# The low-rank products ahead of the RWKV stage, reordered on four engines

## The chip, the cores and the metric

One core of a Trainium2 chip runs the whole program. The metric is the device time of one execution in microseconds (us). TensorE multiplies, VectorE, ScalarE and GpSimd work element by element, and SyncE issues the transfers; in the profile they are PE (PEld for its weight loads), DVE, ACT, POOL and SP. Matrix products land in PSUM, eight banks named `ps`.

## The reference, cut to what matters

One step of a two-layer decoder: an even layer with RWKV-7 time mixing beside mLSTM, an odd layer with retention, each with an MLP, for 512 prompt tokens and 8 sample tokens (520 columns). The change lies in the RWKV mixing of the even layer, between its projections and its recurrence:

```
r, k, v, wd, ad, gd = split(ua_s)
w_log = -softplus(-(w0 + tanh(wd) @ w2)) - 0.5          # decay, 64 -> 512
decay = exp(-exp(w_log))
a = sigmoid(a0 + ad @ a2)                               # rate, 64 -> 512
g = sigmoid(gd) @ g2                                    # gate, 128 -> 512
kk = k * rw_kk;  kk = kk / max(norm(kk per head), 1e-12)
k = k * (1 + (a - 1) * ka)
y, S = recurrence(S, r, decay, k, v, -kk, kk * a)
bonus = sum(r * k * rk per head) * v
out = (head_norm(y) * ln + bonus) * g
```

Eight heads of 64 make 512 channels: four tiles of 128 channels (index `j`), each 520 columns wide.

## The kernel before, in words

Each engine has a list of instructions of its own, written out by hand, and waits on named counters. Only the order within an engine and these counters set when something runs.

The projections end with the sample part of mLSTM. Behind it stands the lora stage, which the change touches: `pe_tiles`, `act_tiles` and `dve_tiles` from the place where the tiles are done, and the head of `pool_rwkv`. TensorE takes twelve products `k` (L1776 to L1786): four of the decay with the weights' rows 0 to 63, four of the rate with rows 64 to 127, four of the gate with all 128 rows. A product has two halves of 260 columns, and each of these is two records in the trace. Products alternate between banks 0, 1 and banks 2, 3, and product `k` waits until ScalarE has read product `k-2`. Between products 5 and 9 TensorE spreads the inverse key norms over the channels (L1795), one burst for each `j`, into banks 4 to 7.

ScalarE (L1731 to L1740) takes the sigmoid of each decay, for each rate a sigmoid (L1733) and the key factor (L1737), and copies the gates. VectorE accumulates the decays (four scans for each `j`, L1681), and for each `j` normalises the keys (L1685), multiplies them by the factor (L1689) and forms the removal vector (L1690). GpSimd makes the bonus input from L1689's result in two operations for each `j` (L727, L730).

Then comes the recurrence, in two halves `h` of four heads and four chunks `g` of 128 tokens. `in_rounds` interleaves the halves. For the first chunk ScalarE needs two exponentials (L654, L657), and VectorE forms four factors (L554 to L560); then TensorE takes the first products (L767, L768) and the bonus sum (L771), and a long chain of small products follows (L746, L787 and others). TensorE's entry to the first products waits for the twelfth output of ScalarE, the last gate copy. The second half's exponentials stand behind the first half's copy L663 on ScalarE. After the recurrence the state of the sample tokens is loaded, and all later work follows.

Of the kernel before, what the change touches and what calls it, by code (L numbers as in the profile page):

```python
# [26 lines left out]
ALU = mybir.AluOpType  # L27
ACT = mybir.ActivationFunctionType

P = 128  # L30
# [178 lines left out]
def program(nc, stop=None, **dram):  # L209

    with ExitStack() as ctx:
# [240 lines left out]
        omka, rn, rn32 = r0.take(4), r0.take(32), r0.take(P)  # L452
        nsum, nvar = r0.take(32), r0.take(32)
# [41 lines left out]
        s_kp, s_bin = sem("keys_mixed"), sem("bonus_input_ready")  # L495
# [148 lines left out]

        def act_rwkv(act):
            a = nc.scalar

            def half(h):
# [3 lines left out]
                def decays(g):  # L652
                    cum = sig[:, 2 * h:2 * h + 2, L * g:L * g + L]
                    a.activation(b.pp[g % 2], by_sub(cum), ACT.Exp, scale=-C0).then_inc(*ready_a[h].step("p"))  # L654
                    if g:
                        act.wait_ge(*ready_d[h].at("kt", g - 1))
                    a.activation(b.qq, cum, ACT.Exp, scale=C0).then_inc(*ready_a[h].step("q"))  # L657
                decays(0)
                for g in range(NG):
# [48 lines left out]
            act.wait_ge(s_one, 5)  # L708
            act.wait_ge(s_cum, 4 * NG)
            in_rounds(half)  # L710

        def pool_rwkv(pool):
# [12 lines left out]
            for j in range(4):  # L725
                pool.wait_ge(s_kp, j + 1)
                nc.gpsimd.tensor_tensor(bon_all[:, j, :], ua[:, j, 1:TP + 1], ua[:, 4 + j, 1:TP + 1],  # L727
                                        ALU.mult).then_inc(s_bin, 1)
                pool.wait_ge(s_bin, 2 * j + 1)
                nc.gpsimd.tensor_scalar(bon_all[:, j, :], bon_all[:, j, :], V("rk", j), None,  # L730
                                        ALU.mult).then_inc(s_bin, 1)
            in_rounds(half)

        def pe_rwkv(pe):
            def half(h):
# [18 lines left out]
                for g in range(NG):  # L754
# [15 lines left out]
                    pe.wait_ge(s_bin, 4 * h + 4)  # L770
# [871 lines left out]
        def dve_tiles(dve):  # L1642
# [34 lines left out]
            for j in range(4):  # L1677
                dve.wait_ge(s_lc, j + 1)
                for g in range(NG):
                    at = sig[:, j, L * g:L * g + L]  # L1680
                    v.tensor_tensor_scan(at, C("reset"), at, 0.0, ALU.mult, ALU.add).then_inc(s_cum, 1)  # L1681
            for j in range(4):
                k_ = ua[:, 4 + j, 1:TP + 1]
                dve.wait_ge(s_kn, j + 1)
                v.scalar_tensor_tensor(kkr[:, j, :], k_, V("kk", j), ps[:, 4 + j, :], ALU.mult,  # L1685
# [4 lines left out]
                v.tensor_tensor(aa[:, j, 0:TP], aa[:, j, 0:TP], kkr[:, j, :], ALU.mult).then_inc(*keyed.step("kka"))  # L1690

# [27 lines left out]
        def act_tiles(act):  # L1719
# [6 lines left out]
            for k in range(12):  # L1726
                act.wait_ge(s_lp, k + 1)
                src = ps[:, 2 * (k % 2):2 * (k % 2) + 2, 0:HALF]
                j = k % 4
                if k < 4:  # L1730
                    a.activation(two(sig[:, j, :]), src, ACT.Sigmoid, bias=V("w0", j)).then_inc(s_lc, 1)  # L1731
                elif k < 8:
                    a.activation(two(aa[:, j, :]), src, ACT.Sigmoid, bias=V("a0", j)).then_inc(s_lc, 1)  # L1733
                    if j == 2:
                        act.wait_ge(s_shf, NA + 1)
                    act.wait_ge(s_lc, k + 1)
                    a.activation(factor[j][:, 0:TP], aa[:, j, 0:TP], ACT.Identity, scale=V("ka", j),  # L1737
                                 bias=omka[:, j:j + 1]).then_inc(s_tb, 1)
                else:
                    a.activation(two(gg[:, j, :]), src, ACT.Copy).then_inc(s_lc, 1)  # L1740
            act.wait_ge(s_out, MIXER_STORES)
            act.wait_ge(s_cso, 16)

        def pe_tiles(pe):
# [31 lines left out]
            for k in range(12):  # L1776
                j = k % 4
                if k == 0:
                    pe.wait_ge(s_rt, 1)
                if k >= 2:  # L1780
                    pe.wait_ge(s_lc, k - 1)
                w = (V("w2a2", j * P, P)[0:64] if k < 4 else V("w2a2", j * P, P)[64:P] if k < 8 else V("g2", j * P, P))
                for hf in range(2):
                    cols = slice(1 + hf * HALF, 1 + hf * HALF + HALF)
                    x = ua[0:64, 12, cols] if k < 4 else ua[64:P, 12, cols] if k < 8 else ua[:, 13, cols]
                    mm = pe.matmul(ps[:, 2 * (k % 2) + hf, 0:HALF], w, x, start=True, stop=True)  # L1786
                mm.then_inc(s_lp, 1)
                if k == 5:
                    pe.wait_ge(*nd2.at("out"))
                if 5 <= k < 9:  # L1790
                    i = k - 5
                    for g in range(NG):
                        for par in range(2):
                            n = (NG * g + i) * 2 + par
                            mm = pe.matmul(ps[SUB * par:SUB * par + SUB, 4 + i, g * P:g * P + P],  # L1795
                                           C("ident")[0:32, n:n + 1].to_broadcast([32, SUB]), rn32[0:32, :],
                                           start=True, stop=True)
                    mm.then_inc(s_kn, 1)
# [993 lines left out]
```

## Time and profile before

| | us |
|---|---|
| median of 3 runs | 2063.67 (2063.45 to 2065.5) |
| the profiled execution, its own time | 2059.21 |
| its span, first to last instruction | 2057.4 |
| PE busy in the span | 1927.8 (94%) |
| DVE, ACT, POOL busy | 962.7, 661.7, 71.4 |
| TensorE's mean granted clock | 0.956 |

Times in the trace count from the start of the span. The profiled execution took 1.8 us outside the span. A busy share is a mean over all stages; the stage of the change covers about 1.6% of the span.

### The profile page before, as it was taken

To read this page: it belongs to the slowest core of one execution; us is meant where nothing else is said; L and a number is where in the kernel's file an instruction comes from. 1 tells how busy PE (TensorE), PEld (TensorE's weight loads), DVE (VectorE), ACT (ScalarE), POOL (GpSimd) and SP (SyncE) were. 2 spreads that over 40 slices of the span, in tenths; PEclk is the share of its full clock that TensorE was granted. 3 is DMA by queue.
4 is the path that set the end of the run, shared out by engine and by line. 5 is a ranking of instruction groups with operands and counts; after the bars stand their busy time and mean duration, and the time that the engine had idled before them with its cause. 6 is when DMAs were issued, how large, how long until landed. Compare 5 with 4: busy or idle time off the path is not lost.

```text
span 2057.4 us, 39793 instructions
## 1 busy us (share of the span) xinstructions
PE 1927.8 (94%) x16927; PEld 1789.6 (87%) x16927; DVE 962.7 (47%) x1497; ACT 661.7 (32%) x910; POOL 71.4 (3%) x70
## 2 busy tenths in 40 slices
PE   7999898996889999999999989999999899999999
PEld 6988876884569999999899966667999799999988
DVE  5655644566125422432556555556631742244244
ACT  4332313332024322332341133345322432233222
POOL 0000002000010000001000000000001000000100
PEclk9999966997699999999999999999999999999999
DMA  5331110002212232333133335444232133333321
GB/s 192 95 113 42 39 44 2 3 4 74 105 62 70 89 90 90 91 93 112 51 120 94 90 116 193 186 184 156 92 92 82 62 92 92 92 93 91 88 97 63
DMA packets 44758, 186.88 MB, mean 91 GB/s; under 512 B 5480, under 2 KB 5992, under 8 KB 39272
## 3 DMA queue, kind: packets, MB, share of 16 engines
q1 hardware_dynamic: 44648, 185.27, 27.6%
q8 instruction: 87, 1.43, 0.3%
q14 instruction: 23, 0.19, 0.0%
HBM read 160.48 MB, written 24.77 MB: 90 GB/s over the span
## 4 chain that ended last, share of the span: by engine, by line
PE 86%; DVE 8%; ACT 2%; issue 2%; DMA 0%; DVEq 0%; SPq 0%; ACTq 0%; POOL 0%; POOLq 0%
PE ps L2218 53%; PE ps L2104 7%; PE ps L1761 3%; PE ps L335 3%; PE ps L746 3%; PE ps L2169 1%; DVE h_a L1992 1%; PE ps L2375 1%; PE ps L2179 1%; PE ps L2163 1%; PE ps L1786 1%; PE ps L353 1%; DVE free L425 1%; ACT w_high L2205 1%; PE ps L2159 1%
## 5 line engine op out<-in xcount | busy, mean ns | idle before, releaser
L2209 DVE TENSOR_TENSOR w_low<-slot,w_high 128x1024 fp32r<-128x1024 f32 x240 | 293.7, 1224 | 493.0 <-ACT w_high L2205 492.8
L2205 ACT ACTIVATE w_high<-slot 128x1024 fp32r<-128x1024 f32 x240 | 254.3, 1060 | 742.4 <-PE ps L2218 687.0
L2218 PE MATMUL ps<-x_high,w_high 128*128 128x260 f32 x1616 | 330.5, 286 | 6.4 <-issue 4.8
L2218 PE MATMUL ps<-x_high,w_low 128*128 128x260 f32 x1616 | 325.8, 283 | 0.0
L2218 PE MATMUL ps<-x_low,w_high 128*128 128x260 f32 x1616 | 325.6, 283 | 0.0
L2218 PE MATMUL ps<-hidden_high,w_high 128*128 128x260 f32 x1536 | 310.8, 283 | 0.1
L2218 PE MATMUL ps<-hidden_high,w_low 128*128 128x260 f32 x1536 | 309.5, 283 | 0.0
L2218 PE MATMUL ps<-hidden_low,w_high 128*128 128x260 f32 x1536 | 309.0, 283 | 0.0
L2218 PEld LDWEIGHTS ps<-x_high,w_high 128*128 128x128 f32 x1616 | 251.4, 189 | 9.2 <-issue 7.6
L2218 PEld LDWEIGHTS ps<-x_high,w_low 128*128 128x128 f32 x1616 | 249.5, 189 | 0.0
L2218 PEld LDWEIGHTS ps<-x_low,w_high 128*128 128x128 f32 x1616 | 249.1, 189 | 0.0
L2218 PEld LDWEIGHTS ps<-hidden_high,w_high 128*128 128x128 f32 x1536 | 237.3, 188 | 1.0 <-DVE hidden_low L416 0.5
L2218 PEld LDWEIGHTS ps<-hidden_high,w_low 128*128 128x128 f32 x1536 | 236.8, 188 | 0.0
L2218 PEld LDWEIGHTS ps<-hidden_low,w_high 128*128 128x128 f32 x1536 | 236.3, 188 | 0.0
L2342 DVE SCALAR_TENSOR_TENSOR free<-ps,rb 128x520 f32<-128x520 f32 x64 | 44.8, 700 | 161.6 <-PE ps L2218 160.8
L2104 PE MATMUL ps<-x_high,w_high 128*128 128x260 f32 x448 | 107.0, 320 | 0.0
L2104 PEld LDWEIGHTS ps<-x_high,w_high 128*128 128x128 f32 x448 | 72.9, 191 | 28.1 <-issue 25.6
L2104 PE MATMUL ps<-x_low,w_high 128*128 128x260 f32 x448 | 90.8, 284 | 0.0
L2104 PE MATMUL ps<-x_high,w_low 128*128 128x260 f32 x448 | 90.7, 284 | 0.0
L2104 PEld LDWEIGHTS ps<-x_high,w_low 128*128 128x128 f32 x448 | 69.8, 190 | 0.0
L2104 PEld LDWEIGHTS ps<-x_low,w_high 128*128 128x128 f32 x448 | 69.8, 190 | 0.0
L353 PE MATMUL ps<-big,con 128*128 128x260 f32 x128 | 39.0, 448 | 29.2 <-ACT big L387 29.2
(554 smaller groups left out, 2514.3 us busy)
## 6 DMA issues: line engine op xcount, KB each, us to landing
slot<-in_w SPq DMA_DIRECT2D x240, 512.0 KB, 3.8
h_a<-in_rst SPq DMA_DIRECT2D x16, 1024.0 KB, 4.9
out_rst_o<-h_a SPq DMA_DIRECT2D x16, 1024.0 KB, 3.9
slot<-in_w SPq DMA_DIRECT2D x2, 2048.0 KB, 8.6
h_a<-in_x SPq DMA_DIRECT2D x4, 520.0 KB, 5.3
h_a<-in_x SPq DMA_DIRECT2D x1, 2080.0 KB, 8.0
out_y<-h_a SPq DMA_DIRECT2D x8, 260.0 KB
con<-in_con SPq DMA_DIRECT2D x1, 2062.0 KB, 15.5
```

The source lines that it names most:

```text
L335: mm = pe.matmul(ps[:, 2 * par + hf, 0:HALF], slot[s][:, at:at + P], rhs(kt, hf), start=(kt == 0), stop=(kt == nk - 1))
L353: mm = pe.matmul(ps[:, 4 + hf, 0:HALF], C("mean_d"), hid[:, 24 + kt, hf * HALF:(hf + 1) * HALF], start=(kt == 0), stop=(kt == KD - 1))
L425: nc.vector.scalar_tensor_tensor(tmp[0], out[:, kt, :], V("norm_g", gain * 8 + kt), rb, ALU.mult, ALU.mult).then_inc(s_res, 1)
L746: mm = pe.matmul(ps[sub_rows[c], b_, off + k.start:off + k.stop], lhs(par, j)[sub_rows[c]], rhs(par, j)[sub_rows[c]], start=start, stop=stop)
L1761: mm = pe.matmul(ps[:, hf, 0:HALF], w[(NB1 + m) % 2][:, at], y(kt, hf), start=(kt == 0 and n == 0), stop=(kt == KD - 1 and n == 2))
L1786: mm = pe.matmul(ps[:, 2 * (k % 2) + hf, 0:HALF], w, x, start=True, stop=True)
L1992: v.scalar_tensor_tensor(r, ps[:, B_S + j % 2, :], ks[:, 2 * h + g % 2, 4 * (g // 2) + j:4 * (g // 2) + j + 1], r, ALU.mult, ALU.add).then ...
L2104: mm = pe.matmul(ps[:, 2 * par + hf, 0:HALF], w[m % 2][:, at], y(kt, hf), start=(kt == 0 and w is wh and lo == 0), stop=(kt == 7 and w is wl))
L2205: nc.scalar.activation(wh[c % 2], raw[c % 4], ACT.Copy).then_inc(s_wh, 1)
L2209: nc.vector.tensor_tensor(wl[c % 2], raw[c % 4], wh[c % 2].bitcast(F32), ALU.subtract).then_inc(s_wl, 1)
L2218: mm = pe.matmul(ps[:, 2 * par + hf, 0:HALF], w[c % 2][:, at], y(kt, hf), start=(start and kt == 0 and w is wh and y is x), stop=(stop and ...
L2342: v.scalar_tensor_tensor(two(tmp[m % 2]), bank(m % 2), 0.0, two(rb), ALU.max, ALU.mult).then_inc(s_bank, 1)
```

## The change

TensorE takes the decay and the rate of one `j` together, half by half, so that rows 0 to 63 and rows 64 to 127 alternate; a `j` has four banks. All four bursts of the key norms follow, in banks 0 to 3, and behind them the four gate products. ScalarE runs a sigmoid on one column of a spare tile as soon as the sample part of mLSTM allows, takes decay, rate and factor for each `j`, then the first exponentials of both halves, and then the gate copies. VectorE makes the bonus input for `j` = 2 and 3 itself, in one operation; GpSimd keeps `j` = 0 and 1.

```diff
@@ act_rwkv
+        def act_decays(act, h, g):
+            b = halves_of_heads[h]
+            cum = sig[:, 2 * h:2 * h + 2, L * g:L * g + L]
+            nc.scalar.activation(b.pp[g % 2], by_sub(cum), ACT.Exp, scale=-C0).then_inc(*ready_a[h].step("p"))
+            if g:
+                act.wait_ge(*ready_d[h].at("kt", g - 1))
+            nc.scalar.activation(b.qq, cum, ACT.Exp, scale=C0).then_inc(*ready_a[h].step("q"))
...
-                decays(0)
...
-                        decays(g + 1)
+                        act_decays(act, h, g + 1)
...
-            act.wait_ge(s_one, 5)
-            act.wait_ge(s_cum, 4 * NG)
@@ pool_rwkv, pe_rwkv
-            for j in range(4):
+            for j in range(2):
...
-                    pe.wait_ge(s_bin, 4 * h + 4)
+                    pe.wait_ge(*((s_bind, 2) if h else (s_bin, 4)))
@@ dve_tiles
+                if j >= 2:
+                    dve.wait_ge(s_kp, j + 1)
+                    v.scalar_tensor_tensor(bon_all[:, j, :], ua[:, j, 1:TP + 1], V("rk", j), k_, ALU.mult,
+                                           ALU.mult).then_inc(s_bind, 1)
@@ act_tiles
+            act.wait_ge(*nd2.at("rinv"))
+            a.activation(sdummy, sdummy, ACT.Sigmoid)
+            for j in range(4):
+                act.wait_ge(s_lp, 2 * j + 1)
+                a.activation(two(sig[:, j, :]), pair(j, 0), ACT.Sigmoid, bias=V("w0", j)).then_inc(s_lc, 1)
+                act.wait_ge(s_lp, 2 * j + 2)
+                a.activation(two(aa[:, j, :]), pair(j, 1), ACT.Sigmoid, bias=V("a0", j)).then_inc(s_lc, 1)
...
             act.wait_ge(s_cso, 16)
+            act.wait_ge(s_kn, 4)
+            act.wait_ge(s_cum, 4 * NG)
+            for h in range(2):
+                act_decays(act, h, 0)
+            for j in range(4):
+                act.wait_ge(s_lp, 8 + j + 1)
+                a.activation(two(gg[:, j, :]), ps[:, 4 + 2 * (j % 2):6 + 2 * (j % 2), 0:HALF],
+                             ACT.Copy).then_inc(s_lc, 1)
@@ pe_tiles
+                for hf in range(2):
+                    for n, r in enumerate([slice(0, 64), slice(64, P)]):
+                        mm = pe.matmul(ps[:, 4 * (j % 2) + 2 * n + hf, 0:HALF], w[r], ua[r, 12, cols(hf)],
+                                       start=True, stop=True)
+                        if hf == 1:
+                            mm.then_inc(s_lp, 1)
+            pe.wait_ge(s_lc, 6)
```

On TensorE, before, the key norms (L1795) stand between rate and gate products (L1786), and each product has a wait:

```order
L1786 MATMUL ps<-big,vec 128x260 [waits lora_outputs]
L1786 MATMUL ps<-big,vec 128x260
L1795 MATMUL ps<-h_a,con 64x128 [waits mlstm1_dve]
L1795 MATMUL ps<-h_a,con 64x128 x7
L1786 MATMUL ps<-big,vec 128x260 [waits lora_outputs]
L1786 MATMUL ps<-big,vec 128x260
L1795 MATMUL ps<-h_a,con 64x128 x8
```

After, from the first product on (L1796 decay and rate, L1805 key norms, L1812 gate):

```order
L1796 MATMUL ps<-big,vec 128x260 [waits bank_free,rms_ready,keys_squared,lora_inputs]
L1796 MATMUL ps<-big,vec 128x260 x3
L1796 MATMUL ps<-big,vec 128x260 [waits mlstm1_dve]
L1796 MATMUL ps<-big,vec 128x260 x3
L1796 MATMUL ps<-big,vec 128x260 [waits lora_outputs]
L1796 MATMUL ps<-big,vec 128x260 x3
L1796 MATMUL ps<-big,vec 128x260 [waits lora_outputs]
L1796 MATMUL ps<-big,vec 128x260 x3
L1805 MATMUL ps<-h_a,con 64x128 [waits lora_outputs]
L1805 MATMUL ps<-h_a,con 64x128 x31
L1812 MATMUL ps<-big,vec 128x260 [waits lora_outputs]
L1812 MATMUL ps<-big,vec 128x260
```

Four products of a `j` now stand behind one wait, and the key norms stand in one run behind all of them and ahead of the gate.

On ScalarE, before, from the last factor on, the gate copies (L1740) stand ahead of the first half's exponentials, and the second half's behind L663:

```order
L1737 ACTIVATE free<-xg,h_a,vec 128x512 [waits lora_outputs]
L1740 ACTIVATE xg<-ps 128x520 [waits lora_products] x4
L654 ACT_TABLE_LOAD [waits ones_ready,decays_cumulated,mlstm_sample_state_stored]
L654 ACTIVATE h_a<-spare 128x4x64 [waits stored]
L657 ACTIVATE h_a<-spare 128x256
L663 ACTIVATE h_b<-ps 128x512 [waits rwkv_half0_dve]
L654 ACTIVATE h_b<-spare 128x4x64
L657 ACTIVATE big<-spare 128x256
```

After, at the same place (L1741 is the factor, L649 and L652 the exponentials, L1751 the gate copy, L665 the former L663):

```order
L1741 ACTIVATE free<-xg,h_a,vec 128x512 [waits lora_outputs]
L649 ACT_TABLE_LOAD [waits key_norms_spread,decays_cumulated,mlstm_sample_state_stored]
L649 ACTIVATE h_a<-spare 128x4x64 [waits stored]
L652 ACTIVATE h_a<-spare 128x256
L649 ACTIVATE h_b<-spare 128x4x64
L652 ACTIVATE big<-spare 128x256
L1751 ACTIVATE xg<-ps 128x520 [waits lora_products] x4
L665 ACTIVATE h_b<-ps 128x512 [waits rwkv_half0_dve]
```

The exponentials have moved ahead of the gate copies, and they wait for all four key norm bursts.

On VectorE, after, the keys of `j` = 2 and 3, with the bonus input L1693 as the new operation in each turn, and the first half's factors (L555, formerly L554) behind them:

```order
L1690 TENSOR_TENSOR xg<-xg,pjw 128x512
L1693 SCALAR_TENSOR_TENSOR slot<-big,vec 128x512 [waits keys_mixed]
L1685 SCALAR_TENSOR_TENSOR pjw<-big,vec,ps 128x512 [waits key_norms_spread]
L1689 TENSOR_TENSOR big<-big,free 128x512 [waits key_factor_ready,keys_normalised]
L1690 TENSOR_TENSOR xg<-xg,pjw 128x512
L1693 SCALAR_TENSOR_TENSOR slot<-big,vec 128x512 [waits keys_mixed]
L639 MEMSET h_a 128x128 [waits mlstm_sample_state_stored,stored]
L639 MEMSET h_a 128x128
L641 MEMSET h_a 128x4 x2
L641 MEMSET h_b 128x4
L641 MEMSET big 128x4
L555 SCALAR_TENSOR_TENSOR h_a<-pjw,h_a 128x256 [waits chunk_decays_half0,keys_normalised,ones_ready]
```

Two operations of 512 columns have come onto VectorE between the key norms and the first chunk; GpSimd has lost four.

## Rows read from the trace of the kernel before

**Rows 1.** The page, chain that ended last: shares of the span by engine.

```profile
PE 86%; DVE 8%; ACT 2%; issue 2%; DMA 0%; DVEq 0%; SPq 0%; ACTq 0%; POOL 0%; POOLq 0%
```

**Rows 2.** The chain of waits from 305 to 346 us: start, duration, engine and line.

```profile
305.33 1.28 ACT L1731
...
307.37 6.71 PE ps L1786 x16
314.08 1.90 PE ps L1795 x16
...
333.07 1.28 ACT L654
...
335.22 0.43 DVE h_a L554
...
336.80 0.73 PE ps L767 x8
```

**Rows 3.** ScalarE's timeline from 306 to 335 us: start, duration, instruction, [idle before, releaser].

```profile
306.63 1.28 ACT L1731 ACTIVATE spare<-ps,vec 128x520 f32<-128x520 f32 x2
...
312.39 0.69 ACT L1733 ACTIVATE xg<-ps,vec 128x520 f32<-128x520 f32 x1 [0.45 <-PE ps L1786]
313.12 0.81 ACT L1737 ACTIVATE free<-xg,h_a,vec 128x512 f32<-128x512 f32 x1
...
332.45 0.60 ACT L1740 ACTIVATE xg<-ps 128x520 f32<-128x520 f32 x1 [0.27 <-PE ps L1786]
...
334.36 0.42 ACT L654 ACTIVATE h_a<-spare 128x256 f32<-128x256 f32 x1
```

**Rows 4.** VectorE's timeline, at 255 us and from 303 to 341 us.

```profile
255.39 1.21 DVE L2209 TENSOR_TENSOR w_low<-slot,w_high 128x1024 fp32r<-128x1024 f32 x1
...
303.49 0.35 DVE L1387 RECIPROCAL h_a<-h_a 128x32 f32<-128x32 f32 x1 [1.22 <-ACT h_a L1434]
...
311.97 1.37 DVE L1681 TENSOR_TENSOR_SCAN spare<-con,spare 128x128 f32<-128x128 f32 x4 [0.36 <-ACT spare L1731]
...
319.96 0.75 DVE L1685 SCALAR_TENSOR_TENSOR pjw<-big,vec,ps 128x512 f32<-128x512 f32 x1 [1.85 <-PE ps L1795]
320.74 0.69 DVE L1689 TENSOR_TENSOR big<-big,free 128x512 f32<-128x512 f32 x1
321.35 0.68 DVE L1690 TENSOR_TENSOR xg<-xg,pjw 128x512 f32<-128x512 f32 x1
...
329.87 0.30 DVE L638 MEMSET h_a<- 128x128 f32 x2
...
340.72 0.98 DVE L554 SCALAR_TENSOR_TENSOR free<-pjw,h_b 128x256 f32<-128x256 f32 x1 [0.68 <-ACT big L657]
```

**Rows 5.** GpSimd's timeline, at 253 us and from 319 to 342 us.

```profile
253.27 3.39 POOL L1701 COPY h_a<-big 128x9 f32<-128x9 f32 x1 [8.92 <-DVE big L1662]
...
319.33 1.56 POOL L730 TENSOR_SCALAR slot<-slot,vec 128x512 f32<-128x512 f32 x1
321.51 1.64 POOL L727 TENSOR_TENSOR slot<-big 128x512 f32<-128x512 f32 x1 [0.62 <-DVE big L1689]
...
340.16 1.26 POOL L720 TENSOR_TENSOR h_b<-h_b,con 128x512 f32<-128x512 f32 x1 [7.48 <-ACT h_b L663]
```

**Rows 6.** Stretches: bounds, length, busy PE, PEld, DVE, ACT, POOL, granted clock, DMA.

```profile
307.40:314.00 6.60, 6.60 (x16) 4.57 (x16) 5.33 (x16) 3.40 (x5) 0.00 (x0) 0.50 0.00 0
...
334.80:348.40 13.60, 8.41 (x122) 6.84 (x124) 6.96 (x15) 2.47 (x6) 2.54 (x2) 0.50 0.00 1
348.40:362.00 13.60, 13.58 (x380) 12.50 (x378) 8.08 (x20) 7.07 (x17) 0.00 (x0) 1.00 0.01 4
```

**Rows 7.** TensorE's timeline: the first and the last products of the stage, and L787.

```profile
303.15 3.83 PE L1786 MATMUL ps<-big,vec 64*128 64x260 f32 x8
...
327.70 4.71 PE L1786 MATMUL ps<-big,vec 128*128 128x260 f32 x12
...
347.24 1.06 PE L787 MATMUL ps<-h_a 64*64 64x128 f32 x14
```

More of the change, by code:

```diff
@@ L452, in program @@
         omka, rn, rn32 = r0.take(4), r0.take(32), r0.take(P)
+        sdummy = r0.take(1)
         nsum, nvar = r0.take(32), r0.take(32)
@@ L1677, in dve_tiles @@
             for j in range(4):
[L1678 removed]
+                dve.wait_ge(s_lc, 2 * j + 1)
                 for g in range(NG):
@@ L1725, in act_tiles @@
             act.wait_ge(s_one, 1)
[L1726 to L1740, printed above, removed]
+            pair = lambda j, n: ps[:, 4 * (j % 2) + 2 * n:4 * (j % 2) + 2 * n + 2, 0:HALF]
+            act.wait_ge(*nd2.at("rinv"))
[5 more added lines that the diff above has]
+                a.activation(two(aa[:, j, :]), pair(j, 1), ACT.Sigmoid, bias=V("a0", j)).then_inc(s_lc, 1)
+                if j == 2:
+                    act.wait_ge(s_shf, NA + 1)
+                act.wait_ge(s_lc, 2 * j + 2)
+                a.activation(factor[j][:, 0:TP], aa[:, j, 0:TP], ACT.Identity, scale=V("ka", j),
+                             bias=omka[:, j:j + 1]).then_inc(s_tb, 1)
             act.wait_ge(s_out, MIXER_STORES)
             act.wait_ge(s_cso, 16)
+            act.wait_ge(s_kn, 4)
[6 more added lines that the diff above has]
+                             ACT.Copy).then_inc(s_lc, 1)
         def pe_tiles(pe):
@@ L1775, in pe_tiles @@
             pe.wait_ge(s_bank, NA + NB1 + 2)
[L1776 to L1782, printed above, removed]
-                for hf in range(2):
-                    cols = slice(1 + hf * HALF, 1 + hf * HALF + HALF)
-                    x = ua[0:64, 12, cols] if k < 4 else ua[64:P, 12, cols] if k < 8 else ua[:, 13, cols]
-                    mm = pe.matmul(ps[:, 2 * (k % 2) + hf, 0:HALF], w, x, start=True, stop=True)
-                mm.then_inc(s_lp, 1)
[L1788 to L1798, printed above, removed]
@@ new lines, in pe_tiles @@
+            pe.wait_ge(s_rt, 1)
+            cols = lambda hf: slice(1 + hf * HALF, 1 + hf * HALF + HALF)
+            for j in range(4):
+                if j == 1:
+                    pe.wait_ge(*nd2.at("out"))
+                if j >= 2:
+                    pe.wait_ge(s_lc, 2 * j - 2)
+                w = V("w2a2", j * P, P)
+                for hf in range(2):
+                    for n, r in enumerate([slice(0, 64), slice(64, P)]):
[3 more added lines that the diff above has]
+                            mm.then_inc(s_lp, 1)
@@ new lines, in pe_tiles @@
+            pe.wait_ge(s_lc, 6)
+            for i in range(4):
+                for g in range(NG):
+                    for par in range(2):
+                        n = (NG * g + i) * 2 + par
+                        mm = pe.matmul(ps[SUB * par:SUB * par + SUB, i, g * P:g * P + P],
+                                       C("ident")[0:32, n:n + 1].to_broadcast([32, SUB]), rn32[0:32, :],
+                                       start=True, stop=True)
+                mm.then_inc(s_kn, 1)
+            for j in range(4):
+                pe.wait_ge(s_lc, 8 if j < 2 else 8 + j - 1)
+                for hf in range(2):
+                    mm = pe.matmul(ps[:, 4 + 2 * (j % 2) + hf, 0:HALF], V("g2", j * P, P), ua[:, 13, cols(hf)],
+                                   start=True, stop=True)
+                mm.then_inc(s_lp, 1)
```

10 lines of the change are left out of this document (2 added, 8 removed).

## Prediction

> **What bounds the kernel now.** I read the page's chain first: PE makes up 86% of the chain that ended last [rows 1], so an edit elsewhere counts only where TensorE waits. Then the chain of waits around the change. It runs through ScalarE's table load, the decay and rate products, the key norm bursts (1.90 us each, a burst of one `j` and the next product taking turns) and the gate products; after the last gate copy comes a second table load, the exponential, VectorE's factors (335.22) and the recurrence's first product at 336.80 [rows 2]. TensorE is the last to arrive from 307 to 332 us at the low clock: 0.50 granted, that is 1.2 GHz, although it is busy all the time [rows 6]. VectorE stands 1.85 us before the second `j`'s key operation, for a burst [rows 4]. So the stage from 303.15, the first product [rows 7], to 336.80 is a chain of 33.65 us, and the recurrence and all that follows hang on its end.
>
> **The change, step by step.** I lay the new chain out on the old time axis.
>
> *Start.* ScalarE's load, 1.28 us, began at 305.33, when the first product was done [rows 2]. Now it hangs on VectorE's reciprocal, which ends at 303.49 + 0.35 = 303.84 [rows 4]: load from 303.9 to 305.2, then the one-column sigmoid, which is in no row; between 0 and 0.6 us (two sigmoids of 520 columns take 1.28, of which the second adds 0.59 [rows 3]); I take 0.15. The first real sigmoid can start at 305.35, as soon as its product is done, if the two row halves run at the same time.
>
> For that form the trace has no row. At the low clock sixteen records of 64-row decay and rate products take 6.71 us, 0.42 each [rows 2], one behind the other. Fourteen records of L787, whose neighbours use the other 64 rows, are done in 1.06 us [rows 7], 0.08 each, with 128 columns instead of 260: scaled by columns 0.15, well under 0.42. Bounds for a `j` of eight records: 4 × 0.42 = 1.7 us in pairs, 8 × 0.42 = 3.4 us one by one. I take pairs, the row nearest.
>
> *ScalarE.* A `j` costs sigmoid 0.59, sigmoid 0.73 until its factor can start (312.39 to 313.12 [rows 3]), factor about 0.73 by the same overlap: 2.05 us. TensorE, with 1.7 us, keeps ahead. The fourth decay is taken at 305.35 + 3 × 2.05 = 311.5 and ends at 312.2; its scans (1.37 us [rows 4]) end at 313.6. The key norm bursts start when the rate of `j` = 2 has been read, at 305.35 + 2 × 2.05 + 0.59 + 0.69 = 310.75, so the first is done at 312.8 and the last, with 4 × 1.90, by 318.5. Each is ahead of VectorE below.
>
> *VectorE, the new end.* Keys start at 313.55. Without disturbance a `j` takes 0.78 + 0.61 + 0.61 = 2.0 us (319.96, 320.74, 321.35 [rows 4]), and 0.65 more for `j` = 2 and 3, whose bonus input is new here: an operation of 512 columns, 0.69 by L1689. That ends at 322.9, the memsets (0.30) at 323.2, against 329.87 + 0.30 before.
>
> But GpSimd now works beside it. The second half's L554 took 0.98 us instead of 0.43 while L720 ran from 340.16 to 341.42, and ended 0.28 behind it [rows 2, 4, 5]. The second L727 started at 321.51 while L1690 ran until 322.03, and ended at 323.15, 1.12 us behind that [rows 4, 5]: without such company it would take some 1.3. A copy of nine columns stood 3.39 us on GpSimd until 256.66, when VectorE's L2209 had ended at 256.60 [rows 4, 5]. So GpSimd waits while VectorE runs operations with two SBUF inputs, and VectorE's next such operation waits once GpSimd has begun. L1685, with one input in PSUM, took 0.75 us at 319.96 under L730, which ran from 319.33 for 1.56 [rows 4, 5]: that is not disturbed.
>
> Before, VectorE waited for bursts at the moments when GpSimd worked; this cover is gone. In turn: L727 of `j` = 0 ends at 315.62 + 1.12 = 316.75 and pushes L1689 of `j` = 1 by 0.27. L730 follows behind L1690 at 317.9, runs 1.4 us (1.56 less the start that it has behind it) to 319.3 and pushes L1689 of `j` = 2 by 0.55. L727 of `j` = 1 gets its turn after the bonus input of `j` = 2, at 321.1, ends at 322.2 and pushes `j` = 3 by 0.26. The last L730 gets its turn at 324.0, when VectorE turns to the memsets, and runs to 325.4; the first factor, ready at 324.3, ends at 325.7 instead of 324.75. Sum: 0.27 + 0.55 + 0.26 + 0.95 = 2.0 us. The three factors behind it take 1.0 us, TensorE starts 0.15 us later: 326.85 instead of 336.80, **9.95 us** less. Bounds: with no blocking 324.85 (11.95 less); with the two L730 blocking nothing, 325.35 (11.45 less).
>
> The Trainium skill, "SBUF — State Buffer", section "Who interferes with whom", says that a VectorE instruction with two SBUF inputs contends with any GpSimd instruction that reads SBUF, and that the first holds the shared port for its whole length. By that rule both L730 block, the 9.95; rows show it for L720 and L727 only.
>
> *What else has to be ready.* The exponentials start behind the last burst: 318.6, load 1.28, four of 0.42 or less [rows 2, 3], done by 321.5, under VectorE. The gate products stand behind the bursts: four of 4 × 0.42 = 1.7 us from 318.5 at the low clock, each with 0.1 to 0.2 of start, end at 325.8, and the copy (0.60 [rows 3]) at 326.4. That leaves 0.4 us. If the clock rises on the way, as it did under the same products (twelve records in 4.71 us, under 12 × 0.42 = 5.04 [rows 7]), the gate is done near 325. GpSimd's last bonus input, 325.4, is also in time. Loading the exponential's table, on the path before, costs nothing now; without that cover it would be 1.28.
>
> The Trainium skill, "ScalarE: Activation LUTs", section "What ACT_TABLE_LOAD costs", gives 2.66 us for a switch with its drain. By that estimate moving one switch off the path would be worth 1.38 us more; the row shows 1.28 and the exponential 0.01 behind it (333.07, 334.36 [rows 2, 3]), so the trace does not agree.
>
> *First chunk of the second half.* Its factors waited 0.68 us for the exponentials behind L663, and L554 lost 0.98 − 0.43 = 0.55 to L720 [rows 4, 5]. Now the exponentials are long done and L554 starts before L720, which starts only after L663: 0.68 to **1.25** us less. I take 1.25. TensorE's list goes on only after that product, so this is on the path too.
>
> *Clock.* The recurrence begins at 0.50 and gets 1.00 at 348.4; before that TensorE is busy 8.41 of 13.6 us, afterwards 13.58 of 13.6 [rows 6]. Where the rise falls against the moved work cannot be read. If 4 of these 8.4 us, the dense part at the end, ran at the full clock, 2 us less; if the low clock held for 4 us more of such work, about 2 us more. I take 0.
>
> *Sum.* 9.95 + 1.25 = 11.2 us. The profiled execution becomes 2059.21 − 11.2 = 2048.0. It lies 4.5 us under the median of the runs, which no part of the change touches, so I take the sum from the median: 2063.67 − 11.2 = **2052.5 us**.
>
> **Rivals.** (A) GpSimd's L730 blocks nothing, since it reads one tensor. For it: L1689 began at 320.74 under the last 0.15 us of an L730 and was not longer [rows 4, 5]; against it: the nine-column copy also reads one tensor and waited. Then the keys are ready 1.5 us earlier and the gate (325 to 326.4) comes last: 10.4 to 11.45 plus 1.25, **2051.4**. (B) The row halves do not overlap. Sixteen products of 0.84 us, 13.4 us from 303.15, end at 316.7; bursts follow, the first at 318.7, and VectorE's keys start near 318.9 instead of 313.55. The end comes 5.35 us later: 5.85 less than now, **2057.8**. Against it speaks L787, for it that L787's tiles differ also in columns. (C) The gain is lost in the recurrence: its products stay at the low clock. At 348.4 to 362 TensorE is busy 13.58 of 13.6 us, so each us at full clock that becomes low adds about 1. It takes some 7 us of such work at the wrong level for no measurable gain, 11.2 for a tie, and more than 15 for slower by over 0.2%, **2068**. Against it: full clock came once the products were dense. (D) The change does little, under 4.1 us: B together with 2 us of clock loss, **2060**.
>
> **How the numbers follow.** Chances: forecast 0.55, A 0.23, B 0.12, D 0.06, C 0.04. The forecast's own range: the bounds of the second half (0.57), the clock (2.0) and the sigmoid (0.45) give 2050 to 2055. Without C and D, at the outer edge of B, the range is 2049.0 to 2058.0, which also takes in the spread of the runs (2 us). About 0.2%, 4.1 us, can be told from no change: faster is the forecast, A and B, 0.90; same is D, 0.06; slower is C, 0.04.
>
> **What would show it.** Right: decay and rate records of L1796 starting in pairs; the first sigmoid near 305.35; sigmoid and factor every 2.05 us with no wait for TensorE; L1689 at 1.0 to 1.3 us for `j` = 1 to 3 and the first L555 near 1.4; the first L767 near 326.85; the second half's L555 at 0.43. Wrong: L1796 records 0.42 apart one by one (B), L1689 at 0.69 throughout (A), TensorE's first L767 waiting for ScalarE's last gate copy, or a granted clock of 0.50 deep in the recurrence (C).

## The result and the profile after

The changed kernel took 2044.01 us (median of 5 runs, 2040.88 to 2049.7), the kernel before beside it 2063.45 (5 runs, 2056.57 to 2065.5): a ratio of 0.9918, interval 0.9893 to 0.9942. It is faster, as forecast, and lies below the range. In four later sets of runs the kernel before had medians of 2059.27 to 2060.95 (11 to 23 runs each), and the changed kernel, once more, 2043.74: some 15 to 17 us, where 11.2 were forecast. The same kernel's executions differ with the granted clock: in the 35 runs of the last set the kernel before took 2053.9 to 2055.7 us at a mean of 0.959 and 2063.2 to 2066.2 at 0.953. The profiled execution took 2045.77 us, span 2044.0, granted clock 0.964.

Its first product begins at 303.43 us, 0.28 later than before [rows 7]. The page's chain, shares by engine, as in [rows 1]:

```profile
PE 88%; DVE 8%; ACT 2%; issue 2%; DMA 0%; DVEq 0%; SPq 0%; ACTq 0%; POOL 0%; POOLq 0%
```

The chain of waits of the changed kernel, its longest pieces (start, duration, engine, line), which answers [rows 2]:

```profile
304.20 1.28 ACT L1732
305.69 0.58 ACT spare L1735
...
311.78 0.59 ACT spare L1735
312.74 1.03 DVE spare L1681 x3
313.77 0.65 DVE pjw L1685
...
319.92 1.76 DVE slot L1693
...
326.32 0.73 PE ps L767 x8
...
329.89 1.40 DVE big L557
332.01 0.73 PE ps L767 x8
```

No product of the stage is in it any more, and no exponential: the load now stands ahead of the first sigmoid, ScalarE sets the pace, then VectorE. TensorE's timeline shows why:

```profile
303.43 5.08 PE L1796 MATMUL ps<-big,vec 64*128 64x260 f32 x24
308.92 1.15 PE L1796 MATMUL ps<-big,vec 64*128 64x260 f32 x8 [0.41 <-ACT xg L1737]
310.93 3.71 PE L1805 MATMUL ps<-h_a,con 32*64 32x128 f32 x64 [0.86 <-ACT xg L1737]
314.58 5.55 PE L1812 MATMUL ps<-big,vec 128*128 128x260 f32 x16
326.32 0.73 PE L767 MATMUL ps<-h_a 64*64 64x128 f32 x8 [6.19 <-DVE h_a L561]
...
332.01 0.73 PE L767 MATMUL ps<-free,big 64*64 64x128 f32 x8 [2.92 <-DVE free L561]
```

Twenty-four records take 5.08 us, where sixteen took 6.71 [rows 2], both for the most part at 0.50: the row halves overlap. TensorE now waits for ScalarE. The four bursts take 3.71 us together, not four times 1.90, and the windows give the reason (length, busy PE, PEld, DVE, ACT, POOL, granted clock):

```profile
303.40:307.90 4.50, 4.50 (x21) 3.40 (x22) 2.19 (x8) 3.86 (x7) 0.00 (x0) 0.50 0.01 4
307.90:314.70 6.80, 5.53 (x79) 4.48 (x76) 5.01 (x14) 5.73 (x9) 0.00 (x0) 1.00 0.00 0
314.70:318.10 3.40, 3.40 (x8) 2.43 (x9) 3.37 (x6) 3.11 (x6) 2.72 (x2) 0.50 0.01 2
...
324.90:338.60 13.70, 9.36 (x140) 7.78 (x142) 7.89 (x15) 1.58 (x3) 2.60 (x2) 0.50 0.01 2
```

The kernel before, from the end of the first stretch of [rows 6]:

```profile
314.00:331.20 17.20, 17.20 (x85) 12.61 (x85) 8.50 (x18) 5.73 (x8) 11.28 (x8) 0.50 0.00 0
```

The clock, at 1.2 GHz through these products before, is now at 2.4 GHz from 307.9 on while the bursts run, at 1.2 GHz for the first 3.4 us of the gate products, and low again as the recurrence begins. VectorE's timeline, beside [rows 4]:

```profile
313.69 0.72 DVE L1685 SCALAR_TENSOR_TENSOR pjw<-big,vec,ps 128x512 f32<-128x512 f32 x1
...
316.43 0.99 DVE L1689 TENSOR_TENSOR big<-big,free 128x512 f32<-128x512 f32 x1
...
318.71 0.69 DVE L1689 TENSOR_TENSOR big<-big,free 128x512 f32<-128x512 f32 x1
...
319.92 1.76 DVE L1693 SCALAR_TENSOR_TENSOR slot<-big,vec 128x512 f32<-128x512 f32 x1
...
323.58 0.75 DVE L1693 SCALAR_TENSOR_TENSOR slot<-big,vec 128x512 f32<-128x512 f32 x1
...
324.74 0.43 DVE L555 SCALAR_TENSOR_TENSOR h_a<-pjw,h_a 128x256 f32<-128x256 f32 x1
...
329.47 0.41 DVE L555 SCALAR_TENSOR_TENSOR free<-pjw,h_b 128x256 f32<-128x256 f32 x1
329.81 1.48 DVE L557 TENSOR_TENSOR big<-xg,big 128x256 f32<-128x256 f32 x1
```

and GpSimd's, beside [rows 5]:

```profile
315.29 1.58 POOL L727 TENSOR_TENSOR slot<-big 128x512 f32<-128x512 f32 x1 [23.79 <-DVE big L1689]
316.96 2.40 POOL L730 TENSOR_SCALAR slot<-slot,vec 128x512 f32<-128x512 f32 x1
319.34 1.79 POOL L727 TENSOR_TENSOR slot<-big 128x512 f32<-128x512 f32 x1
321.23 1.88 POOL L730 TENSOR_SCALAR slot<-slot,vec 128x512 f32<-128x512 f32 x1
329.67 1.34 POOL L720 TENSOR_TENSOR h_b<-h_b,con 128x512 f32<-128x512 f32 x1 [6.56 <-ACT h_b L665]
```

VectorE is held up three times, each time under a GpSimd operation with two inputs: L1689 under the first L727 (0.30 over its clean 0.69), L1693 under the second (1.01 over the 0.75 of the other L1693), L557 under L720 (1.06 over 0.42). The L1689 at 318.71 under L730 has its clean 0.69; there GpSimd's own L730 is the longer one, 2.40 and 1.88 instead of 1.56.

The Trainium skill, "SBUF — State Buffer", section "Who interferes with whom", says that a VectorE instruction with two SBUF inputs contends with a GpSimd instruction that reads SBUF, and that the order of issue decides who waits. The trace agrees that they contend; that an L730 which began first holds VectorE up, as the forecast's terms for L1689 and L555 had it, it does not show: the 0.69 at 318.71 speaks against it.

### The profile page after: what moved, and what is told of

Its sections match the earlier page's. It is cut to its first block, busy times and chain, and to the rows that moved or that the text cites. A ratio compares the mean times of both kernels' runs of the same rounds, so it can differ in the third digit from the quotient of the medians.

```text
span 2044.0 us, 39792 instructions
## 1 busy us (share of the span) xinstructions
PE 1911.8 (94%) x16927; PEld 1779.6 (87%) x16927; DVE 965.4 (47%) x1499; ACT 660.3 (32%) x911; POOL 66.3 (3%) x66
## 4 chain that ended last, share of the span: by engine, by line
PE 88%; DVE 8%; ACT 2%; issue 2%; DMA 0%; DVEq 0%; SPq 0%; ACTq 0%; POOL 0%; POOLq 0%
PE ps L2234 55%; PE ps L2120 7%; PE ps L1771 3%; PE ps L335 3%; PE ps L746 3%; PE ps L2391 2%; PE ps L2185 1%; DVE h_a L2008 1%; PE ps L2195 1%; PE ps L2179 1%; PE ps L353 1%; PE ps L2175 1%; PE ps L2132 1%; ACT w_high L2221 1%; DVE free L425 1%
## 6 DMA issues: line engine op xcount, KB each, us to landing
slot<-in_w SPq DMA_DIRECT2D x2, 2048.0 KB, 8.4
```

## The experiments

There are two theories. **A**: only the waits at the stage count; the gain is what the first products of the recurrence come earlier, about 11 us. **B**: besides, the clock is low for shorter stretches elsewhere, because the later work starts elsewhere. The rivals of the forecast are tried beside them. Where the stage starts differs between executions of the same kernel (299.34 and 303.43 us in two of the changed one, 298.96 to 306.86 over all profiles), and this lies ahead of every edit, so all times in this table count from the first product of the stage: the first product of the recurrence (L767), the last operation of the recurrence (L635, start), and the tail, from there to the start of the program's last operation (L2434). There is one profiled execution of each; the medians are over the runs given, and differences between them contain the start of the stage as well.

```
kernel                          L767   L635    tail    median (runs), lowest to highest
before                          33.65  177.74  1573.34 2063.45 (5)  2056.57-2065.50
e4 before, spare column         34.46  178.88  1573.77 2059.27 (12) 2054.21-2062.19
e16 before again                34.51  179.01  1573.57 2058.62 (12) 2053.91-2066.17
changed                         22.89  167.07  1570.33 2044.01 (5)  2040.88-2049.70
e8 changed again                22.90  166.66  1569.85 2043.74 (6)  2040.47-2051.95
e1 halves in turn               22.89  167.46  1573.88 2046.41 (4)  2043.28-2053.87
e12 gate first                  30.04  174.42  1574.30 2050.79 (6)  2046.96-2060.56
e7 exponentials behind gate     22.89  167.31  1573.31 2048.41 (6)  2043.10-2052.27
e6 table load late              24.21  167.49  1569.94 2045.55 (6)  2043.30-2048.73
e2 bonus all on GpSimd          21.95  166.49  1573.91 2047.24 (4)  2042.84-2051.27
e15 13 memsets                  26.25  170.30  1573.37 2051.70 (12) 2043.92-2058.09
e9 26 memsets                   29.61  173.26  1572.84 2053.59 (12) 2050.65-2058.18
e3 50 memsets                   35.80  179.18  1572.65 2061.97 (12) 2054.32-2064.80
e10 20 unread products          27.25  169.09  1572.95 2051.91 (6)  2047.93-2055.26
e14 12 unread products          22.90  165.27  1572.80 2040.95 (6)  2040.10-2049.26
e5 factors ahead                22.90  162.37  1571.84 2044.32 (5)  2042.69-2045.05
e11 ahead, 20 products          25.40  162.44  1571.54 2042.58 (5)  2042.08-2044.88
e13 ahead, 12 products          23.44  161.99  1574.26 2041.08 (6)  2037.32-2043.90
```

**Halves in turn.**

```diff
-                for hf in range(2):
-                    for n, r in enumerate([slice(0, 64), slice(64, P)]):
+                for n, r in enumerate([slice(0, 64), slice(64, P)]):
+                    for hf in range(2):
```

> The four products of a j stand row half by row half (both column halves of rows 0 to 63, then both of rows 64 to 127). Theory (neighbours on different rows run at the same time, and this is what keeps TensorE ahead of ScalarE): the decay and rate records start one by one, 0.42 us apart at the low clock, and the first L767 comes 3 to 5.5 us later than 326.3, near 330; the run is 3 to 5.5 us longer than the changed kernel, if the clock is no better. Rival (ScalarE's 2.05 us for a j bounds the stage whatever TensorE does): the first L767 within 0.7 us of 326.3, the run not longer.

TensorE's timeline of this run:

```profile
298.96 6.65 PE L1796 MATMUL ps<-big,vec 64*128 64x260 f32 x32
306.46 5.81 PE L1805 MATMUL ps<-h_a,con 32*64 32x128 f32 x64 [0.85 <-ACT xg L1737]
```

Thirty-two records in 6.65 us, of which some 5.5 at 0.50: decay and rate of one `j`, with no wait between them, overlap also when they do not alternate piece by piece. The theory's records one by one did not come. The first L767 comes after the same 22.89 us; alternating is worth nothing here. The ratio was 0.9942 (0.9921 to 0.9964).

**Gate first**, with the copies ahead of the exponentials.

```diff
+            for j in range(4):
+                pe.wait_ge(s_lc, 8 if j < 2 else 8 + j - 1)
...
             for i in range(4):
                 for g in range(NG):
```

> The gate products go back ahead of the key norms, and the gate copies ahead of the exponentials; halves and j stay as changed. Theory (the order of gate and key norms carries half of the gain): key norms start some 5.5 to 6.5 us later (four gate products of 1.4 us and a copy), VectorE's first key 16 to 17 us behind the first product instead of 10.26, the recurrence's first product 28 to 29 us behind it instead of 22.89, the time about 2050. Rival (the alternating halves carry it, the gate is hidden either way): the first key stays within 1 us and the time at 2044.

TensorE's timeline, and VectorE's first key:

```profile
306.86 6.65 PE L1796 MATMUL ps<-big,vec 64*128 64x260 f32 x32
316.44 6.74 PE L1803 MATMUL ps<-big,vec 128*128 128x260 f32 x16 [2.93 <-ACT xg L1737]
323.11 4.48 PE L1811 MATMUL ps<-h_a,con 32*64 32x128 f32 x64
```

```profile
324.25 0.75 DVE L1685 SCALAR_TENSOR_TENSOR pjw<-big,vec,ps 128x512 f32<-128x512 f32 x1 [7.04 <-PE ps L1811]
```

The first key comes at 17.39 us instead of 10.26, and L767 7.1 us later: the rival, that the gate is hidden either way, falls. VectorE stands 7.04 us for TensorE. The time, 2050.79 (0.9948, 0.9934 to 0.9963), is 7 us up; the profiled execution, 2060.56, was the longest of the six. So of the 10.8 us in the stage about 7 hang on the key norms being ahead of the gate.

**Exponentials behind the gate**, in the halves' loop as before.

```diff
+                act_decays(act, h, 0)
                 for g in range(NG):
...
-            for h in range(2):
-                act_decays(act, h, 0)
```

> The first exponentials of each half stand again inside the halves' loop, behind the gate copies. Theory A (only waits at the stage count): ScalarE has its gate copies done by about 317.5 on the changed kernel's axis and the load and four exponentials, 2.9 us, by about 321, still under VectorE's keys and bonus inputs, which end at 324.3; the first half's first product stays within 0.3 us, the second half's exponentials come at most 0.7 us too late for its factors, and the time rises by 0 to 0.7 us. Theory B (the tail behind the recurrence has one of two lengths, near 1570 or near 1573 us) adds 0 or 3 us.

L767 at 22.89 again: with the key norms done early, the first half's exponentials are hidden in either place. The second half's first product comes 0.26 later, and the recurrence's end 0.24. The median, 2048.41 (0.9935, 0.9918 to 0.9951), is 4 us up, but the interval overlaps those of the changed kernel.

**Table load late.**

```diff
-            act.wait_ge(*nd2.at("rinv"))
-            a.activation(sdummy, sdummy, ACT.Sigmoid)
```

> The one-column sigmoid is left out, so ScalarE's table load, 1.28 us, stands again behind the first product. Theory A: the first real sigmoid, the fourth decay and the first L767 come about 1.1 us later than in the changed kernel against the first product, and the time rises by about 1.1 us. Rival: the load is hidden anyway behind TensorE's products, and nothing moves (within 0.4 us in the stage). Theory B adds up to 2 us of either sign by later low-clock stretches.

L767 comes 1.32 us later, as theory A has it, but the second half's first product only 0.8 later, the recurrence's end 0.4 to 0.8, and the time is 2045.55 (0.994, 0.9926 to 0.9955). In this execution the clock was still high at the first half's first products and low for 10.2 us from 328.3, not for 13.7 from 324.9, which probably gave the rest back.

**Bonus input all on GpSimd**, and the column alone in the kernel before.

```diff
-            for j in range(2):
+            for j in range(4):
...
-                if j >= 2:
-                    dve.wait_ge(s_kp, j + 1)
-                    v.scalar_tensor_tensor(bon_all[:, j, :], ua[:, j, 1:TP + 1], V("rk", j), k_, ALU.mult,
```

> The changed kernel with the bonus input of all four j on GpSimd, as before. Theory (both engines want the port; what VectorE saves in two operations, 0.69 and 1.76 us, it gives back when L555 to L561 meet GpSimd's remaining operations): the first L767 between 324.5 and 327.5, no change of the run that can be measured. Rival (taking the work off GpSimd is what paid): the first L767 later than 328, the run over 2 us longer.

VectorE's timeline:

```profile
326.17 1.52 DVE L561 TENSOR_TENSOR h_a<-big,h_a 128x256 f32<-128x256 f32 x1
```

Taking the two operations off VectorE again saves 0.94 us up to L767, though L561 now meets an L727 (1.52 instead of 0.42); at the recurrence's end 0.6 of it or less is left. So this part of the change did not pay at L767. The median (2047.24) does not tell the two kernels apart.

> The kernel before with nothing but the spare column of the changed kernel, which moves the tiles behind it by four bytes. Both theories: no change, the run within 4 us of before; the spread of its executions shows what the medians of two kernels can differ by without a cause in the code, expected 5 to 9 us between the lowest and the highest. Rival (the place of the tiles matters): 4 us or more under before.

A ratio of 0.9996 (0.9985 to 1.0007): the spare column alone changes nothing that can be measured, so no part of the gain is seen to come from the tiles that it moves.

**The recurrence put back**, by memsets in a chain ahead of VectorE's first factor (50, 26 or 13).

```diff
+            for n in range(50):
+                v.memset(s_end[n % 2], 0.0).then_inc(s_zero, 1)
+                dve.wait_ge(s_zero, n + 3)
```

> The changed kernel with fifty small fills of a tile that is filled with zeros anyway, one waiting for the other, on VectorE ahead of the first chunk's factors: about 10 us, so that the recurrence and all behind it start about where they did before. Theory A (the stage alone gained, 10.5 us in the first L767; the 6 us that the medians show beyond it are where low clock stretches happened to fall in these executions): the run is 10 us longer than the changed kernel, near 2054, 6 to 8 us under before. Theory B (they depend on when the later stages start): the run comes out within 2 us of before, near 2061, and the low stretches near 990, 1180 and 1980 us have the lengths of before (6.8 us).

> The changed kernel with 26 memsets in a chain, each behind the one before, ahead of VectorE's first factor: by the 0.26 us that each of 50 took, the recurrence starts about 6.8 us later than in the changed kernel. Theory A (a delay at this place costs its own length): 2044.0 + 6.8 = 2050.8. Theory B (later low-clock stretches hang on when the later stages start): the low stretches near 990, 1180 and 2055 us come out at 3.4 or 6.8 us each, and the time lies off 2050.8 by up to 4 us, on the upper side if they have the longer length.

> Thirteen memsets in a chain ahead of the first factor, 3.4 us. A delay that costs its own length gives 2044.0 + 3.4 = 2047.4. By the runs with 26 and 50 memsets (6.7 us cost 6.2 to 6.6 at the recurrence's end and 8.7 at the kernel's; 12.9 us cost 12.1 and 14.4) it would cost about 3.2 at the recurrence's end, and the tail behind it has either the shorter length, near 1570 us, or the longer, near 1573: 2047 or 2050.

The chains put the first L767 back by 12.9, 6.7 and 3.4 us. Against the first profile of the changed kernel 12.1, 6.2 and 3.2 of them are left at the recurrence's end, at the program's end 14.4, 8.7 and 6.3, and in the medians 18, 9.7 and 7.8. Against the changed kernel's own profiles the tail is 2.3 to 3.5 us longer in all three, as theory B has it. But e1, e2 and e7, which delay nothing, have the same long tail; against these the delays cost 10.5 to 11.4, 4.8 to 5.7 and 2.3 to 3.3 us at the program's end, less than their length. So that the delay lengthens the tail is not shown. What is shown is the main thing: the ratio with 50 is 1.0004 (0.9991 to 1.0017), its recurrence ends where that of before did (179.18, and 177.74 to 179.01), and the whole gain is gone.

**Both kernels again**, nothing edited.

> The changed kernel once more, with nothing edited, as the measure for the other runs of this set: 2044.0 by its first five runs; within 3 us of that if the spread of these runs (8 us from first to last) is all that differs.

> The kernel before, once more. If the tail behind the recurrence is longer in it by its work's place and not by chance of one execution, it is again near 1573 us, with low stretches of 6.8 us near 997, 1188 and 1987 us; if it is chance, it may come out near 1570.

In these five profiles the tail goes with the kernel: 1573.34 and 1573.57 before (1573.77 with the column), 1570.33 and 1569.85 after. (Of the three low stretches that were expected again in e16, the one at 1988 us had 3.4 us, not 6.8.) The two ends of the tail, in the changed kernel and then in the kernel before:

```profile
470.50 0.42 DVE L635 TENSOR_TENSOR slot<-ps,free 128x256 f32<-128x256 f32 x1
2040.83 0.70 DVE L2434 TENSOR_TENSOR h_a<-h_b,free 128x520 f32<-128x520 f32 x1
480.89 0.42 DVE L634 TENSOR_TENSOR slot<-ps,free 128x256 f32<-128x256 f32 x1
2054.23 0.70 DVE L2418 TENSOR_TENSOR h_a<-h_b,free 128x520 f32<-128x520 f32 x1
```

Windows of the changed kernel behind the recurrence (columns as above):

```profile
980.00:987.00 7.00, 3.82 (x23) 2.88 (x22) 1.83 (x2) 1.86 (x3) 0.00 (x0) 1.00 0.38 121
987.20:990.40 3.20, 2.82 (x7) 2.27 (x8) 2.93 (x1) 0.24 (x1) 0.00 (x0) 0.50 0.07 29
990.60:994.00 3.40, 3.40 (x17) 2.93 (x17) 3.19 (x5) 1.73 (x3) 0.00 (x0) 1.00 0.00 0
```

and of the kernel before in e16, at the same work:

```profile
988.00:995.00 7.00, 4.02 (x29) 3.56 (x29) 1.83 (x2) 1.69 (x2) 0.00 (x0) 1.00 0.36 93
995.20:998.40 3.20, 2.42 (x6) 1.42 (x6) 1.32 (x1) 0.60 (x1) 0.00 (x0) 0.50 0.29 115
998.60:1001.80 3.20, 3.20 (x9) 2.50 (x8) 3.13 (x3) 0.60 (x1) 0.00 (x0) 0.50 0.00 0
```

Before, TensorE is busy for 5.62 us at 0.50 (2.42 and 3.20), after for 2.82, and then the clock is back: 2.8 us less of such work. If it takes half as long at the full clock, as the bursts did (16 records in 1.97 us at 0.50, 64 in 3.71 at 1.00), that is an estimated 1.4 us at this place. Of the 18 profiled executions only three have short stretches both here and near 1178 us, the changed kernel's two and e6, and they have the three shortest tails. Over the whole tail, summed from each trace's record of the granted clock, it was at 0.50 for 88.7 us in these three, 92.2 in e5 and e11 (1571.84 and 1571.54), and 95.6 or 99.0 in the other thirteen (1572.65 to 1574.30): the tail's length goes roughly with the time at the low clock.

What decides that time is open. The place alone does not: e1, e2 and e7, whose recurrence ends within 0.6 us of the changed kernel's, have the long tail. Nor does one profile stand for its kernel: both profiled executions of the changed kernel had a mean granted clock of 0.964, and four of its eleven runs, at 0.959 to 0.961, took 2046.7 to 2052.0 us and have no profile. So it is not shown whether the short tail belongs to the change or to the executions that were profiled.

**TensorE kept busy** through its wait, by 20 or 12 products that nobody reads.

```diff
+            pe.wait_ge(*keyed.at("kkn", 0))
+            for n in range(12):
+                pe.matmul(ps[:, 0, 0:HALF], V("g2", 0, P), ua[:, 13, cols(n % 2)], start=True, stop=True)
             pe.wait_ge(s_shf, NA + 1)
             pe.wait_ge(s_lc, 12)
```

> Twenty products of 260 columns that nobody reads are put behind the gate products, where TensorE of the changed kernel stands 6.19 us; at the 0.27 us of the gate's own at the high clock they take 5.4 us. Theory B (the clock falls to 0.50 in the recurrence because TensorE stood before it): the low stretch of 13.7 us from 324.9 is gone or shorter, and the recurrence's last product comes 1 to 4 us earlier against the first product of the stage. Theory A (clock does not matter here): the stretch stays and nothing moves, within 0.5 us; if the twenty end behind VectorE's factors, up to 1 us later.

> The changed kernel with twelve unread products, 5.4 us, where TensorE stands 6.19 us; nothing else. If the low stretch of 13.7 us goes, as it did with twenty, but the recurrence is not held up: its end 1.5 to 3 us earlier than in the changed kernel (167.07 us behind the first product), the time 2041 to 2043. Rival: the second half's wait of 2.9 us behind it brings the low clock back, and nothing moves.

Twenty were too many, by a price read wrongly: a product is two records, 0.45 us. They took 8.95 us and held L767 up by 4.4 us; yet the recurrence ended only 2.0 to 2.4 later, with 3.4 us left of the low stretch of 13.7. Twelve fit: L767 at 22.90, and the low stretch is 6.8 us, in a window of e14:

```profile
328.80:335.60 6.80, 4.64 (x72) 3.87 (x76) 3.49 (x6) 0.60 (x1) 2.68 (x2) 0.50 0.00 0
```

The recurrence's end is 1.4 to 1.8 us earlier than in the changed kernel's two profiles, at the lower edge of what was expected. The median is 2040.95 (0.991, 0.9887 to 0.9933), and the interval overlaps those of the changed kernel; the profiled execution, with the long tail, was one of the two longer ones, 2046.33. The length of this stretch also differs with nothing kept busy (10.2 us in e1, e2 and e6), so one profile each with twelve and twenty makes the clock the likely cause, not a certain one.

**Factors ahead**: VectorE makes both halves' first factors before either half's round; then with the products.

```diff
-        def in_rounds(half):
+        def in_rounds(half, ahead=False):
...
+            if ahead:
+                for p in parts:
+                    next(p)
...
                 receptance(0)
+                yield
```

> VectorE makes both halves' first-chunk factors before either half's round begins. In the changed kernel TensorE stands 2.92 us ahead of the second half's first product and VectorE's L557 takes 1.48 us beside GpSimd's L720. Theory A (only the waits at the stage count): the second half's first L767 comes 2 to 3.5 us earlier against the first half's, the first half's own stays within 1.5 us, and the time falls by about 2 us against the changed kernel. Theory B (later low-clock stretches also hang on when the later stages start): the same in the stage, but the later lengths may change, so the time may come out 0 to 5 us lower.

> Both halves' first factors ahead of the rounds (2.9 us in the stage, 4.6 us at the recurrence's end in the run that had it alone) and the twenty unread products together. If the clock's fall is what the products prevent, the recurrence's end comes 1 to 3 us earlier than with the factors alone, and the time 2039 to 2043; if the shorter low stretch of 6.8 us that the factors alone already had is all there is, nothing is added, 2044.

> The factors ahead with twelve unread products instead of twenty. Twenty took 8.95 us, 0.45 each, where TensorE stands some 6.2 us, so the recurrence started 2.5 us later than with the factors alone; twelve take 5.4 us and fit. If the high clock in the recurrence's start is kept, the recurrence's end comes 1 to 2.5 us earlier against the first product than with twenty (162.44 us), and the time is 2039 to 2042; if the idle that is left is enough to bring the low clock back, 2044 as with the factors alone.

TensorE's timeline with the factors ahead, where 2.92 us of wait stood:

```profile
328.00 1.22 PE L775 MATMUL ps<-slot,con 128*128 128x256 f32 x2
329.15 0.72 PE L771 MATMUL ps<-free,big 64*64 64x128 f32 x8
```

The second half's first product comes 2.7 us after the first half's instead of 5.7, since no factor meets L720. The recurrence ends 4.3 to 4.7 us earlier than in the changed kernel's two profiles, more than the wait, and its low stretch is 6.8 us instead of 13.7. The median, 2044.32 (0.9933, 0.9919 to 0.9947), shows none of it: the 2 us of theory A did not come.

With twenty products in addition (e11) L767 comes 2.5 us later and the recurrence ends at the same time (162.44), not 1 to 3 us earlier; 2042.58 lies in the range expected. With twelve (e13), which still hold L767 up by 0.5, the recurrence's end is 0.45 earlier than that, less than the 1 to 2.5 expected, although no low stretch is left in its first chunks:

```profile
319.60:326.40 6.80, 6.80 (x105) 5.30 (x105) 6.10 (x19) 0.75 (x2) 0.99 (x1) 1.00 0.00 1
326.40:333.00 6.60, 6.60 (x194) 6.13 (x191) 5.06 (x11) 2.73 (x7) 1.55 (x2) 1.00 0.02 5
```

That version has the lowest single run (2037.32) and the lowest ratio of all, 0.9903 (0.9882 to 0.9924), with a median of 2041.08. It beats the kernel before clearly; against the changed kernel (0.9918 and 0.9938 in its two sets) the intervals overlap. Its recurrence ends 5 us earlier, and its tail, in the one profile, is 4 us longer.

## Why the prediction was right in direction and 8 us off

- **Start, ScalarE, row halves: right.** First sigmoid 305.35 forecast, 305.60 measured, with 0.28 of shift; one `j` every 2.01 to 2.07 us (2.05); first key 313.55, and 313.69. Rival B falls: 24 records in 5.08 us, and e1 shows that pairing needs no alternation.
- **GpSimd beside VectorE, 2.0 us: 1.3.** L727 pushed VectorE by 0.30 and 1.01, L730 by nothing, and no GpSimd operation met the first L555 (0.43; 1.4 was forecast). The forecast read its rule from L720 and L727, which have two tensor inputs, and from a copy that waited, and stretched it to L730. Rival A is right on L730, and wrong that the gate then comes last: its last copy ends at 320.76, because the bursts ran at the high clock, and the gate in part. No piece of either is on the chain of waits, so the higher clock did not shorten VectorE's path; at the forecast's low clock the gate would have ended at 326.4, level with the first L767 at 326.32.
- **First chunk of the second half, 1.25 us: 0.27.** The wait for the exponential went, and L555 was clear of L720, but L720 then met the next factor, L557, for 1.06 us. The forecast asked whether L554 would meet L720, not what would meet it instead. e5 shows the full price of that place, 3 us.
- **The stage together: right, in part by luck.** 9.95 was forecast for the first L767, and 10.76 came (11.6 against e16). 11.2 was forecast for both halves, and the second half's came 11.0 us earlier: 0.8 too little at the first product and 1.0 too much at the second cancel. At the recurrence's end it is 10.7 between the first two profiles, and 11.7 between the means of three executions of before (one with the spare column) and two of after.
- **"Clock. I take 0": the step that failed.** I looked for the clock where the moved work lies. There it is worth some 2 us (e14: 1.4 to 1.8), but in the first two profiles the change did not move it: 13.7 us low before and after. The term left out the clock behind the recurrence. There, with nothing edited, the tail of the changed kernel's two profiles is 3.5 us shorter (means 1573.56 and 1570.09), with 88.7 us at the low clock instead of 99.0. Whether the change causes that stays open: variants of it that end the recurrence at the same time (e1, e2, e7) have the long tail.
- **"I take the sum from the median": the other step that failed.** Three runs gave 2063.67; sets of 11 to 23 runs of the same kernel gave 2059.27 to 2060.95. The base was 2.7 to 4.4 us too high. From the profiled execution the sum was 2048.0.

The first two profiled executions split without a rest to speak of: 13.4 us between 2059.21 and 2045.77 are 10.7 up to the recurrence's end and 3.0 of tail, less 0.3 by which the stage began later. For the medians the terms add up roughly: 2063.67 less 3.4 of base, 11.7 of stage and 3.5 of tail is 2045.1, against 2043.74 and 2044.01. The intervals of the two ratios, some 12 to 22 and 8 to 17 us, do not by themselves show that more than the stage was gained. Rivals C and D did not come; C looked for a cost of the clock within the recurrence, while the difference that the profiles show lies behind it.

## What to carry to other kernels

When several engines stand around one stage, put the work on whose result the longest chain hangs first on the shared engine: moving the key norms ahead of the gate was worth 7 of some 11 us, while, once that was done, alternating the row halves was worth nothing and moving the exponentials 0.3 us in the second half. After removing a collision between VectorE and GpSimd, ask which instruction stands in its way next. And take the base from as many runs as the difference needs, and count the clock of later stages as an uncertainty of its own, here 3 to 4 us between profiles, even where no instruction of them is touched. One profile shows one execution; look where its time and its clock lie among the kernel's other runs before reading a small difference from it.

## What the runs showed of the hardware that was not expected

Products of 64 rows on the two row halves ran side by side in either order (32 records in 6.65 us one half after the other, some 5.5 of them at 0.50; 16 in 6.71, all at 0.50, where only one half was in use). A GpSimd operation with one tensor input (L730) was stretched from 1.56 to 2.40 us beside VectorE, without slowing it. With twelve unread products in a wait of 6.19 us, the low stretch behind it was 6.8 us instead of 13.7 and the recurrence ended 1.4 to 1.8 us earlier, in one profile.
